# RWKV front: products ordered by weight, broadcasts among the v products, two products of a block on GpSimd, low-rank part of tile 1 under its mixing

## The reference, cut to the part that the change touches

The model has a Conformer-convolution layer and an RWKV-7 layer, each followed by a squared-ReLU MLP. The change is in the front of the RWKV layer: everything from the normalised input to the operands of the recurrence.

## Time and profile before

| | |
|---|---|
| time, median of 3 runs | 2956.9 us (2941.29 to 3061.79) |
| profiled execution | 2938.1 us, its span 2936.4 us |
| PE busy | 2391.5 us (81%) |
| DVE busy | 1375.1 us (47%) |
| ACT busy | 1016.5 us (35%) |
| POOL busy | 342.2 us (12%) |
| mean granted TensorE clock, core 0 | 0.888 |
| k or r product of a block, 384 columns, in steady run (group 1) | 1.46 to 1.48 us |
| its sum of log decays | 0.83 us |
| four v products, 384 columns | 5.37 us |
| four v products, 320 columns | 4.52 us |
| product of two f32 operands of 512 columns on GpSimd | 1.35 us |
| product of 384 columns on VectorE | 0.55 us, 0.47 us apart |
| DMA of 1 MB of k, r, v weights, issue to landing (median) | 9.9, 11.1, 11.3 us |

### The profile page before, as it was taken

One profiled execution on the slowest core, in us unless ns is written; L12 is line 12 of the kernel. 1 busy time (PEld: TensorE's weight loads), 2 busy tenths in 40 slices (PEclk: granted clock), 3 DMA queues, 4 the chain that ended last, 5 costly groups with the idle time before them and its releaser, 6 DMA issues.

```text
span 2936.4 us, 66085 instructions; the slowest of 8 cores (2911.7 to 2936.4 us)
## 1 busy us (share of the span) xinstructions
PE 2391.5 (81%) x28270; PEld 1550.2 (53%) x28270; DVE 1375.1 (47%) x2520; ACT 1016.5 (35%) x1915; POOL 342.2 (12%) x382
## 2 busy tenths in 40 slices
PE   4878996866788779699967669998969987667999
PEld 2545663456355455366535654665536644564466
DVE  4545247445453664453565545414454356454531
ACT  2134233345332031431444552313143144454321
POOL 1000000011212520000001112100000000112100
PEclk7999997778699989899977977999989997797899
DMA  8726415630266372271346022917146054502531
GB/s 173 115 29 95 80 16 87 95 57 5 45 101 99 115 155 33 43 115 30 58 78 111 5 43 38 133 47 141 30 66 109 15 96 64 88 4 45 80 55 40
DMA packets 169055, 207.89 MB, mean 71 GB/s; under 512 B 8860, under 2 KB 134044, under 8 KB 167843
## 3 DMA queue, kind: packets, MB, share of 16 engines
q0 software_dynamic: 151312, 170.40, 37.8%
q1 hardware_dynamic: 17459, 33.27, 3.8%
HBM read 353.08 MB, written 16.58 MB: 126 GB/s over the span
## 4 chain that ended last, share of the span: by engine, by line
PE 64%; DVE 14%; issue 8%; ACT 6%; DMA 5%; POOL 2%; SPq 1%; DVEq 0%; POOLq 0%; ACTq 0%
PE pp L511 14%; PE pp L527 13%; PE pp L697 9%; PE pp L429 4%; PE pp L415 4%; DVE AR L1562 3%; PE pp L956 2%; DMA ring<-w_r 2%; PE pp L625 2%; PE pp L466 2%; PE pp L646 2%; DMA ring<-w_in 1%; PE pp L351 1%; PE pp L635 1%; PE pp L665 1%
## 5 line engine op out<-in xcount | busy, mean ns | idle before, releaser
L527 PE MATMUL pp<-AR 128*128 128x384 bf16 (+2 forms) x3072 | 475.8, 314 | 0.0
L511 PE MATMUL pp<-AR,ring 128*128 128x320 bf16 (+2 forms) x3072 | 458.2, 312 | 11.5 <-DMA ring<-w_in 9.3
L697 PE MATMUL pp<-AR 64*64 64x64 bf16 x13200 | 316.4, 205 | 156.4 <-issue 109.9
L511 PEld LDWEIGHTS pp<-AR,ring 128*128 128x128 bf16 x3072 | 301.0, 98 | 167.9 <-issue 13.3
L697 PEld LDWEIGHTS pp<-AR 64*64 64x64 bf16 x13200 | 291.8, 121 | 179.9 <-issue 177.7
L527 PEld LDWEIGHTS pp<-AR 128*128 128x128 bf16 x3072 | 302.9, 99 | 158.2
L1668 DVE TENSOR_TENSOR AR<-pp,AR 128x384 bf16<-128x384 f32 (+2 forms) x384 | 199.3, 521 | 250.6 <-ACT AR L1177 250.0
L1080 ACT ACTIVATE sq<-hT 128x384 bf16<-128x384 f32 (+2 forms) x240 | 113.4, 491 | 570.5 <-DVE hT L1674 435.4
L1177 ACT ACTIVATE AR<-pp 128x384 f32<-128x384 f32 (+2 forms) x384 | 177.1, 461 | 289.4 <-PE pp L511 256.3
L429 PE MATMUL pp<-AR 128*128 128x384 bf16 (+1 forms) x1488 | 230.4, 312 | 0.0
L1895 DVE TENSOR_TENSOR AR<-pp,AR 128x512 bf16<-128x512 f32 x165 | 111.2, 689 | 164.7 <-PE pp L697 162.9
(11 more groups left out here) (271 smaller groups left out, 3340.7 us busy)
## 6 DMA issues: line engine op xcount, KB each, us to landing
AR<-w_out POOLq DMA_DIRECT2D x48, 1024.0 KB, 17.5
ring<-w_in POOLq DMA_DIRECT2D x48, 1024.0 KB, 11.0
ring<-w_pw POOLq DMA_DIRECT2D x24, 512.0 KB, 8.9
ring<-w_k POOLq DMA_DIRECT2D x12, 1024.0 KB, 9.9
ring<-w_r POOLq DMA_DIRECT2D x12, 1024.0 KB, 11.1
ring<-w_v POOLq DMA_DIRECT2D x12, 1024.0 KB, 11.3
AR<-xp SPq DMA_DIRECT2D x15, 512.0 KB, 7.5
y_p<-AR SPq DMA_DIRECT2D x15, 512.0 KB, 10.3
```

Of the source, the lines that this page charges most:

```text
L511: m = e.matmul(ps[b][:, 0:n], wt[:, k, fi * 128:(fi + 1) * 128], hnb[:, k, c0:c0 + n], k == 0, k == 7)
L527: m = e.matmul(ps[b][:, 0:n], wo[:, f, o * 128:(o + 1) * 128], hid[t][:, f, 0:n], f == 0, f == 31)
L697: m = e.matmul(ps[bank][q, j * 64:(j + 1) * 64], l[q, j, :], r[q, j, :], pi == 0, pi == len(pairs) - 1)
```

```diff
 # TensorE, front
-                i = 0
-                for p in range((n + 127) // 128):
...
+                for i in range(6 if t == 0 else 4):
+                    decay(i)
                 w.wait_ge(*at("f_lg", g, t))
                 for o in range(8):
...
                     e.matmul(ps[2 + o % 2][:, 0:n], W2A2[64:128, o * 128:(o + 1) * 128], lo1[64:128, 0:n], True, True).then_inc(*sig("f_am", g, t, o))
+                if t == 1:
+                    decay(4)
+                    decay(5)
...
+                def proj_k(o):
...
+                    if oi >= 2:
+                        w.wait_ge(*at("f_sq", g, t, o - 2))
+                        w.wait_ge(*at("fgd.f_kp", g, t, o - 2))
+                    elif hf == 1:
+                        w.wait_ge(*at("f_vT", g, t, o - 2))
+                    else:
+                        w.wait_ge(*at("f_sg", g, t, 5))
...
+                def unit(o):
+                    hf, oi = o // 4, o % 4
+                    w.wait_ge(*at("fgd.f_ssl", g, t, hf))
+                    if oi < 2:
+                        w.wait_ge(*at("lmb.f_pc", g, t, o + 2))
+                    else:
+                        w.wait_ge(*at("f_kkn", g, t, o - 2))
+                    e.matmul(ps[4 + o % 2][:, 0:n], indT[0:8, oi, :], ssh[0:8, 0:n], True, False)
+                    e.matmul(ps[4 + o % 2][:, 0:n], indT[0:8, oi, :], ssl[0:8, 0:n], False, True).then_inc(*sig("f_rb", g, t, o))
+
+                for h in (0, 4):
+                    proj_k(h)
+                    proj_k(h + 1)
+                    k_sum(h)
+                    proj_k(h + 2)
+                    k_sum(h + 1)
+                    proj_k(h + 3)
+                    k_sum(h + 2)
+                    proj_r(h)
+                    k_sum(h + 3)
+                    proj_r(h + 1)
+                    proj_r(h + 2)
+                    s_sum(h)
+                    proj_r(h + 3)
+                    s_sum(h + 1)
+                    proj_v(h)
+                    s_sum(h + 2)
+                    proj_v(h + 1)
+                    unit(h)
+                    s_sum(h + 3)
+                    proj_v(h + 2)
+                    unit(h + 1)
+                    proj_v(h + 3)
+                    unit(h + 2)
+                    unit(h + 3)
 # ScalarE, front
+                if t == 0:
+                    decay()
+                    rate()
+                else:
+                    rate()
+                    decay()
...
                         if o >= 2:
-                            w.wait_ge(*at("fgd.f_kt", g, t, o - 2))
+                            w.wait_ge(*at("fp.kt", g, t, o - 2))
+                            w.wait_ge(*at("fgd.f_ae", g, t, o - 2))
...
                         w.on(e.activation(e2[:, o % 2, 0:n], ps[b][:, 0:n], AF.Exp, scale=CDEC)).then_inc(*sig("lmb.f_e2", g, t, o))
...
 # VectorE, front
+        def mix_t1(g):
+            c0, n = TT[1]
...
+            for k in range(8):
+                w.on(e.scalar_tensor_tensor(hn[:, k, 1:1 + n], hT[:, k, c0:c0 + n], cv(R_NMIX + 1, k), rs[:, 1, 0:n], ALU.mult, ALU.mult)).then_inc(*sig("fmx.f_hn", g, 1, k))
...
+            for k in range(8):
...
+                w.on(e.tensor_tensor(xx[:, 0:n], hn[:, k, 0:n], hn[:, k, 1:1 + n], ALU.subtract)).then_inc(*sig("fmx.f_xx", g, 1, k))
...
-                        w.on(e.tensor_tensor(aF[:, o, 0:n], aF[:, o, 0:n], e2[:, o % 2, 0:n], ALU.mult)).then_inc(*sig("fgd.f_ae", g, t, o))
-                        w.wait_ge(*at("fgd.f_kp", g, t, o))
-                        w.on(e.tensor_tensor(ktT[t][:, o, :], u, e2[:, o % 2, 0:n], ALU.mult)).then_inc(*sig("fgd.f_kt", g, t, o))
+                        w.on(e.scalar_tensor_tensor(aF[:, o, 0:n], aF[:, o, 0:n], -1.0, e2[:, o % 2, 0:n], ALU.mult, ALU.mult)).then_inc(*sig("fgd.f_ae", g, t, o))
...
-                        w.on(e.tensor_tensor(kq, kk[:, oi, 0:n], ps[4 + o % 2][:, 0:n], ALU.mult)).then_inc(*sig("f_kkn", g, t, o))
+                        w.on(e.tensor_tensor(kq, kq, ps[4 + o % 2][:, 0:n], ALU.mult)).then_inc(*sig("f_kkn", g, t, o))
...
-                        w.on(e.scalar_tensor_tensor(c3(atT[t][:, o, :]), c3(kq), -1.0, e1[:, oi, 0:nch, 0:64], ALU.mult, ALU.mult)).then_inc(*sig("f_at", g, t, o))
 # GpSimd, new
+        def front(g, t):
+            n = TT[t][1]
+            nch = nchunks(t)
+            pb = 14 + 7 * t
+
+            def kt(o):
+                w.wait_ge(*at("fgd.f_kp", g, t, o))
+                w.wait_ge(*at("lmb.f_e2", g, t, o))
+                e.tensor_tensor(out=ktT[t][:, o, :], in0=up[:, o % 4, 0:n], in1=e2[:, o % 2, 0:n], op=ALU.mult).then_inc(*sig("fp.kt", g, t, o))
+
+            def a_t(o):
+                w.wait_ge(*at("f_kkn", g, t, o))
+                e.tensor_tensor(out=atT[t][:, o, :].rearrange("p (c s) -> p c s", s=64), in0=kk[:, o % 4, 0:n].rearrange("p (c s) -> p c s", s=64),
+                                in1=e1[:, o % 4, 0:nch, 0:64], op=ALU.mult).then_inc(*sig("fp.at", g, t, o))
+
+            load(g, pb + 3)
+            for h in (0, 4):
+                for o in range(h, h + 4):
+                    kt(o)
+                load(g, pb + 4 + 3 * h // 4)
+                load(g, pb + 5 + 3 * h // 4)
+                for o in range(h, h + 3):
+                    a_t(o)
+                load(g, pb + 6 + 3 * h // 4)
+                a_t(h + 3)
```

More of the change, by code:

```diff
@@ L262, in program @@
     e2 = area(o2 + 18528, [2, 384], F32)
-    up = area(o2 + 21600, [2, 384], F32)
-    kn = area(o2 + 24672, [2, 384], F32)
+    up = area(o2 + 21600, [4, 384], F32)
     ksq = area(o2 + 27744, [2, 384], BF16)
@@ L570, in front, with decay @@
                 w.wait_ge(*at("f_lo", g, t))
-                i = 0
-                for p in range((n + 127) // 128):
+                def decay(i):
+                    p, hh = i // 2, i % 2
                     rows = min(128, n - 128 * p)
[L574 to L589, removed]
+                    b = (4, 5, 0, 1)[i % 4]
+                    if i >= 4:
+                        w.wait_ge(*at("f_sg", g, t, i - 4))
+                    elif t == 0:
+                        w.wait_ge(*at("m2_res", g, 0, 12 + i))
+                        if first and i >= 2:
+                            w.wait_ge(*at("fsa.f_she", i - 2))
+                    elif i < 2:
+                        w.wait_ge(*at("f_kkn", g, 0, 6 + i))
+                    else:
+                        w.wait_ge(*at("f_vT", g, 0, 6 + i - 2))
+                    e.matmul(ps[b][0:rows, :], lo1[0:64, p * 128:p * 128 + rows], W2A2[0:64, hh * 512:(hh + 1) * 512], True, False)
+                    e.matmul(ps[b][0:rows, :], onesb[0:2, 0:rows], w0r[0:2, hh * 512:(hh + 1) * 512], False, True).then_inc(*sig("f_sm", g, t, i))
+                for i in range(6 if t == 0 else 4):
+                    decay(i)
                 w.wait_ge(*at("f_lg", g, t))
@@ L600, in s_sum, with k_sum @@
                     e.matmul(ps[7][0:16, 0:n], ind[:, o, :], rkb[:, o % 2, 0:n], o == 0, o == 7).then_inc(*sig("f_s", g, t, o))
-                def k_sum(hf, oi):
-                    w.wait_ge(*at("f_sq", g, t, 4 * hf + oi))
+                def k_sum(o):
+                    hf, oi = o // 4, o % 4
+                    w.wait_ge(*at("f_sq", g, t, o))
                     if oi == 0 and hf == 0:
@@ L607, in k_sum @@
                         w.wait_ge(*at("f_mx", g, t, 0))
[L608 to L676, removed]
@@ L677, in front @@
-                s_sum(6)
-                s_sum(7)
+                    e.matmul(ps[6][0:8, 0:n], ind[:, oi, 0:8], ksq[:, oi % 2, 0:n], oi == 0, oi == 3).then_inc(*sig("f_ks", g, t, o))
+                def proj_k(o):
+                    hf, oi = o // 4, o % 4
+                    pk = pb + 1 + 3 * hf
+                    w.wait_ge(*at(ringk(pk), pk))
+                    wt = ringv(pk)
+                    if oi >= 2:
[6 more added lines that the diff above has]
+                    for k in range(8):
+                        w.wait_ge(*at("fmx.f_mk", g, t, k))
+                        m = e.matmul(ps[o % 2][:, 0:n], wt[:, k, oi * 128:(oi + 1) * 128], xk[:, k, 0:n], k == 0, k == 7)
+                    m.then_inc(*sig("f_k", g, t, o))
+                    if oi >= 2:
+                        w.wait_ge(*at("lmb.f_pc", g, t, o - 2))
+                    elif hf == 1:
+                        w.wait_ge(*at("f_kkn", g, t, o - 2))
+                    for p in range((n + 127) // 128):
+                        rows = min(128, n - 128 * p)
+                        m = e.matmul(ps[4 + o % 2][:, p * 128:p * 128 + rows], sig_t[0:rows, p, o * 128:(o + 1) * 128], tri[0:rows, 0:rows], True, True)
+                    m.then_inc(*sig("f_cs", g, t, o))
@@ new lines, in proj_r @@
+                def proj_r(o):
+                    hf, oi = o // 4, o % 4
+                    pr = pb + 2 + 3 * hf
+                    w.wait_ge(*at(ringk(pr), pr))
+                    wt = ringv(pr)
+                    if o >= 2:
+                        w.wait_ge(*at("fgd.f_rt", g, t, o - 2))
```

(132 more changed lines are left out.)

42 lines of the change are left out of this document (10 added, 32 removed).

## The result

| | before | after |
|---|---|---|
| time, median | 2944.17 us (5 runs, with the three of above) | 2902.04 us (5 runs) |
| ratio | | 0.9845, 95% interval 0.9805 to 0.9884 |
| profiled execution, longest span | 2938.1, 2936.4 us (core 0) | 2900.3, 2898.8 us (core 3) |
| span of core 0 | 2936.4 us | 2884.3 us |
| mean span of the 8 cores | 2924.5 us | 2883.8 us |

The kernel is 1.55% faster, about 45 us by the ratio. I had forecast 82. In some executions the cores of one die show a lower granted clock and the time is some per cent longer: the ratio compares executions without this, the medians hold all. The start was also lower than the 2957 us that I subtracted from: the median of five is 2944 us.

What follows compares the result with a forecast made beforehand. TensorE was taken to pace the front. Half savings of 4.7, 8.3, 5.1 and 7.5 us plus 8.4 gave 34 a group, 102 in three; less 20 for weights, 2957 - 82 = 2875 us, 8 times in 10 between 2838 and 2925.

Steps and rivals of the forecast that it cites:

- late weights: Front, next half's k weights: issued behind four GpSimd products, about 4 us after their slot comes free; 20 us taken off.
- TensorE sets the pace, with holes ahead of and in the broadcasts: Front: TensorE paces it; normaliser, broadcast and VectorE chain do not overlap r, k, v products; next product takes 2.74 us.
- The low-rank part saves 8.4 us a group: End of tile 1's mixing to first k product: of 12.2 us only six sigmoids, 3.8 us, stay; saves 8.4 us.
- A half of 384 columns will take 22.3 us, one of 320 columns 20.5: Front halves: tile 0's 22.3 us, tile 1's about 20.5; with tails, savings of 4.7, 8.3, 5.1 and 7.5 us.
- The small products and their waits: Each tile 0 half, besides k products with their sums: 5.4 us of r, 5.4 of v, 2 of small products.
- The half-speed start: Each half of the front: first product after the normaliser, broadcast and VectorE chain takes 2.74 us, the next 1.47 us.
- The end of a second half: Front, each tile's second half: a tail of 1.5 us added to its time.
- GpSimd's products take 1.0 us and are not on the path: Front: GpSimd's 384-column product estimated at 1.0 us from 1.35 of 512; VectorE loses 1.9 us per half and side.
- The strongest case against, GpSimd holding back exponentials: Front: GpSimd products, much slower beside VectorE, delay 48 exponentials by 1.5 us each, 72 us; about 2950 us with late weights.
- e2: A buffer in the front, not a forecast term: exponentials make it, and u is multiplied by it to give ktT.

## Why the gain came, and why it was half of the forecast

The measured outcome is 2902.0 us against 2944.2, ratio 0.9845 (0.9805 to 0.9884), about 45 us. It comes from two parts that nearly add up. The low-rank part of tile 1 under its mixing, put alone on the old kernel, gives 0.9942 (0.9913 to 0.9971) and takes 21.2 us off the three fronts. The new order with the broadcasts among the v products, without the low-rank part, takes 28.1 us off them; both together take 46.4. GpSimd's two products have no part in it: with both back on VectorE the kernel had 0.9835 (0.9814 to 0.9855) of the time before.

I had forecast 82 us and given "faster by over 2%" 0.70 and "within 2%" 0.26; it came to 1.55%. The time of 2902 us still lies between the 2838 and 2925 us that I had named, and that owes something to luck: a term of 20 us for late weights, which cost about 4, made up for part of what the sum lacked.

**TensorE sets the pace, with holes ahead of and in the broadcasts.** Right for the broadcasts: with them among the v products, the stage from the start of tile 0's second half to the mixing fell from 97.4 to 83.8 us in three groups. Its first k product took 2.74 us at half speed before, on the core and in the group that I read (1.5 to 2.7 us over all cores), and 1.46 us after. Not right was that r, k and v products followed one another without a hole. In both second halves of that group the first r product waited for its weights, and over all cores and groups the kernel before waited 5.0 us a core for front weights. The kernel before, PE, core 0:

```profile
1456.30 1.46 PE L646 MATMUL pp<-AR,ring 128*128 128x384 bf16 x8 [1.21 <-DMA ring<-w_r]
...
1545.99 1.25 PE L646 MATMUL pp<-AR,ring 128*128 128x320 bf16 x8 [1.36 <-DMA ring<-w_r]
```

**The low-rank part saves 8.4 us a group.** Right, a little over-sized: from the end of mixing to tile 1's first k product 12.2 us passed in group 1 on core 0 and 4.2 us after; the mean of all cores and groups fell from 11.6 to 4.2 us, 22.1 us in all against 25 forecast. Only the six decay sigmoids are left in it.

**A half of 384 columns will take 22.3 us, one of 320 columns 20.5.** This is the step that failed. It was a sum of durations in steady run. From its first k product to the end of its last broadcast (mean of the cores and groups) tile 0's halves took 25.8 and 24.5 us and tile 1's 23.6 and 22.4 us, 10.7 us a group more than the sum, so 32 of the 50 us by which the four halves fell short (26.6 us came of 76.8). The other 16 to 18 us stand behind the last broadcasts. The terms that were missing, with their size:

- The small products and their waits, the largest term. Behind the k products of a half I had put 5.4 us of r, 5.4 of v and 2 of small ones, 12.8 us in tile 0 and 11.0 in tile 1. In tile 0 the r stretch took 6.8 us and that of v and the broadcasts 7.8, so 14.6; in tile 1 they took 12.8. That is 7.1 us a group, 21 in all. A small product between two large ones takes 0.26 us from its start to the next, not the 0.16 of products in a run; the large one ahead of it takes 1.41 us to the next start instead of about 1.31 (32 in a run took 5.37 us); and one sum in each half waits 0.4 us for ScalarE's square. These are rows of the change, core 0:

```profile
1419.16 0.33 PE L603 MATMUL pp<-AR,ind 128*16 128x384 bf16 x1
1419.42 1.47 PE L650 MATMUL pp<-AR,ring 128*128 128x384 bf16 x8
1420.83 0.33 PE L603 MATMUL pp<-AR,ind 128*16 128x384 bf16 x1
1421.09 1.47 PE L665 MATMUL pp<-AR,ring 128*128 128x384 bf16 x8
```

- The half-speed start. I saw that the first product of every half ran at half speed and counted it as gone in all of them. It goes only where the new order closes the hole ahead of it. Ahead of a tile's first half stand the rate products that ScalarE paces, or the mixing, and those holes stay: the half-speed start behind them costs 1.8 us in tile 0 and about 2 us in tile 1. With TensorE kept busy under the mixing, tile 1's first k product took 1.25 us instead of 2.29 and its k stretch shrank by 2.0 us a group. In three groups this is 11 to 12 us.
- The end of a second half. I gave it 1.5 us. Up to the mixing of tile 1 it is 2.1 us in group 1 on core 0 from the end of the last broadcast, and up to the loop 3.8 us, behind GpSimd's last product; with that product on VectorE 3.0 us.

In tile 1's first half this left no gain at all: 74.7 us before and after, where 15.3 had been forecast. Late weights have a share in that: with the next k weights issued earlier it took 72.4 us.

**Weights come late and cost 20 us.** The mechanism was right, the size wrong. The front's products waited 4.0 us a core for weights, less than the 5.0 us before. With the next k weights issued ahead of GpSimd's fourth product the front was 4.1 us shorter and the time 0.9834 (0.9804 to 0.9865) of before. The 20 us were a guess that hid part of the error above: without them the forecast would have been 102 us.

**GpSimd's products take 1.0 us and are not on the path.** They take 1.04 us for 384 columns, so the estimate from 512 was good, and 1.23 us where VectorE works beside them. They are on the path in three small places: the loop's start, the start of mixing, and the weights. Together these cost 4.2 us of front more than VectorE's relief is worth.

**The strongest case against, GpSimd holding back exponentials.** Didn't come: none of the exponentials that make e2 (48 on each of the 8 cores) had an idle time that the profile puts down to GpSimd. In the k stretch TensorE waited 1.8 us in all for VectorE on core 0 (6 times, at most 0.6) and not for GpSimd.

The front's saving (46.4 us, mean of cores) and that of the span (40.7) differ by 6 us, no more than the scatter. What the mean span holds outside the front was 2488.8 us before and 2494.5 after, but also 2484.0 with the order alone, 2494.0 with the low-rank part alone and 2490.0 with both products on VectorE; and the mean span of one and the same kernel, that with the low-rank part alone, ran from 2897.2 to 2909.0 us in nine executions. TensorE's waits for MLP weights did grow, from 7.1 to 11.7 us in the mean of the cores, and were 10.1 with the order alone and 6.5 with the low-rank part alone, so they come with the new order; but the span outside the front did not follow them, and no run isolates what they cost.

## What to carry to other kernels

When a reorder closes holes on the busiest engine, ask of each half-speed product which hole makes it slow, and count it as gained only where that hole is closed. Sum a stretch by start-to-start times of its own rows, small products and waits included, and not by steady durations of the large ones: here that was 2 to 5 us of a 22 us half, and half of the forecast gain. Read a start from all cores and groups: the 2.74 us at the start of tile 0's second half stood in 4 of 24 starts. Work moved off VectorE, which had slack, brought nothing here, and where GpSimd's slower product ended a stage it cost a little.

## What the hardware showed

A product of two SBUF operands on VectorE that starts under one of GpSimd's ends only after it. Timelines of DVE and then of POOL, the change, core 0:

```profile
1408.05 0.56 DVE L1863 SCALAR_TENSOR_TENSOR AR<-AR 128x384 f32<-128x384 f32 x1 [7.93 <-ACT PC L1293]
...
1410.01 1.17 DVE L1863 SCALAR_TENSOR_TENSOR AR<-AR 128x384 f32<-128x384 f32 x1
1411.11 0.54 DVE L1865 TENSOR_TENSOR AR<-AR,pp 128x384 f32<-128x384 f32 x1
```

```profile
1409.74 1.04 POOL L2168 TENSOR_TENSOR AR<-AR 128x384 bf16<-128x384 f32 x1 [13.34 <-DVE AR L1865]
...
1455.76 0.94 POOL L2172 TENSOR_TENSOR AR<-AR 128x384 bf16<-128x384 f32 x1
```

The a·e2 product takes 1.17 us where GpSimd's runs to 1410.78, and 0.56 alone. It ends at 1411.18, 0.40 us after GpSimd's, and so do the others: 249 of the 384 a·e2 products on the 8 cores began under a GpSimd product, and they ended 0.35 to 0.53 us after it, about the 0.49 us (median of both widths) that one takes alone. A copy of eight columns (L1814) took 1.56 us from 1455.18 to 1456.74, and 0.17 us in the kernel before. GpSimd issued a DMA from 1454.79 and ran its last product from 1455.76 to 1456.70; the copy began under the first and ended behind the second, and why it was held over both no run shows. It makes up the 1.3 us by which the mixing of group 1 grew. The Trainium skill, page "SBUF — State Buffer", section "SBUF: two separate sides", says that VectorE and GpSimd share a pair of ports as an exclusive lock held for the whole instruction. The trace agrees for the a·e2 product, with 1.17 us against 0.56.

A GpSimd product of 384 columns takes 1.04 us and VectorE's 0.55. The Trainium skill, "GPSIMD Engine Reference", section "4.1 Engine selection", puts two-input operations there at about twice VectorE's time; this trace agrees.

Tile 1's first k product ran at half speed (2.29 us, granted clock 0.50, the 1.2 GHz level) when TensorE had been idle for 7 us shortly before it (from 1470.6 to 1477.6 us), and at full speed (1.25 us, granted clock 1.00, the 2.4 GHz level) when filling products had kept it busy. The Trainium skill, "TensorE: Matmul & The Clock Gate", section "What's actually happening", calls the slow clock the default that activity releases; the two traces agree.
